# A fused decoder layer: which engine turns the scan's x, the norm's roots and the attention probabilities

## What was changed

- VectorE turns the first two of a group's four x tiles in blocks of 32x32 (`x_turn`, 16 instructions a group, at the end of the group's own units and the start of the next); TensorE still turns the other two. ScalarE takes the SiLU of the first two tiles earlier and apart.
- VectorE turns the norm's roots in blocks of 32x32 (`root_rows`, 16 instructions a group). GpSimd then scales the gated norm in two multiplications of 128x1024 (`y_scale`), which VectorE did before.
- The logits of the two query blocks are packed by a maximum from three column blocks into two, so that exponentials, normalization and transposes handle two (4 transposes for a pair of heads). After ScalarE's copy GpSimd multiplies by two masks to spread them into three again (`att_masks`). The steps of the attention stand in other units.

```diff
+            def y_scale(k):
+                po.wait_ge(y_rt, k + 1)
+                out = acts[:, ds(k * 4, 4), :]
+                po.tensor_tensor(out, y[:], ysum[:, None, :].to_broadcast([P, 4, SEQ]), ALU.mult)
+                po.drain()
+                po.tensor_tensor(out, out, pcol("ssm_norm", k * 4, 4)[:, :, None].to_broadcast([P, 4, SEQ]),
+                                 ALU.mult).then_inc(y_kept, 1)
...
+            def att_masks(h, i):
+                po.wait_ge(pt_kept, h * 4 + (i + 1))
+                p = pT[:, i % 2].rearrange("p (j c n) -> p j c n", j=2, c=3)
+                po.tensor_tensor(p[:, :, 2, :], p[:, :, 1, :], triu[:, None, :].to_broadcast([P, 2, P]), ALU.mult)
+                po.tensor_tensor(p[:, :, 1, :], p[:, :, 1, :], strict[:, None, :].to_broadcast([P, 2, P]),
+                                 ALU.mult).then_inc(pt_ready, 1)
...
+                ve.tensor_tensor(lg[:, i, :, P:2 * P], lg[:, i, :, P:2 * P], lg[:, i, :, 2 * P:3 * P], ALU.max)
+                ve.drain()
                 mx = pairs(S[:, 0, :])
-                ve.tensor_reduce(mx[:, :, 0:1], lg[:, i, :, 0:P], op=ALU.max, axis=AX.X)
-                ve.tensor_reduce(mx[:, :, 1:2], lg[:, i, :, P:3 * P], op=ALU.max, axis=AX.X)
+                ve.tensor_reduce(mx[:, :, :, None], packed(i), op=ALU.max, axis=AX.X)
...
-                ve.tensor_tensor(lg[:, i, :, 0:P], lg[:, i, :, 0:P], r[:, :, 0:1].to_broadcast([P, 2, P]), ALU.mult)
-                ve.tensor_tensor(lg[:, i, :, P:3 * P], lg[:, i, :, P:3 * P], r[:, :, 1:2].to_broadcast([P, 2, 2 * P]),
+                ve.tensor_tensor(packed(i), packed(i), pairs(S[:, 5, :])[:, :, :, None].to_broadcast([P, 2, 2, P]),
                                  ALU.mult).then_inc(probs_ready, 1)
...
+            def x_turn(g, q):
+                if q == 0:
+                    ve.wait_ge(sx_ready, g + 1)
+                src = sv[q * B32:(q + 1) * B32, 0:2, :].rearrange("p i (c n) -> p i c n", c=TT)
+                for j in range(P // B32):
+                    dst = xd[j * B32:(j + 1) * B32, :, 0:2 * P].rearrange("p c (i n) -> p i c n", i=2)
+                    ve.transpose(dst[:, :, :, q * B32:(q + 1) * B32], src[:, :, :, j * B32:(j + 1) * B32])
...
-                ve.tensor_copy(rb[:], rstd[:, :, None].to_broadcast([P, TT, P])).then_inc(y_spread, 1)
-
-            def ssd_scale(k):
-                ve.wait_ge(y_rt, k + 1)
-                for i in range(4):
-                    last = ve.scalar_tensor_tensor(out=acts[:, ds(k * 4 + i, 1), :].rearrange("p a n -> p (a n)"),
-                                                   in0=y[:, i, :], scalar=pcol("ssm_norm", k * 4 + i),
-                                                   in1=ps[:, M + 3, 0:SEQ], op0=ALU.mult, op1=ALU.mult)
-                last.then_inc(y_kept, 1)
+                ve.tensor_copy(rb[:, :, 0:B32], rstd[:, :, None].to_broadcast([P, TT, B32]))
+                ve.drain()
+
+            def root_rows(j):
+                dst = ysum[j * B32:(j + 1) * B32, :].rearrange("p (t n) -> p t n", t=TT)
+                for q in range(P // B32):
+                    last = ve.transpose(dst[:, :, q * B32:(q + 1) * B32], rb[q * B32:(q + 1) * B32, :, 0:B32])
...
                 for j in range(2):
-                    for c in range(3):
-                        o = (3 * j + c) * P
-                        last = pe.transpose(ps[:, M + 2 + o // 512, o % 512:o % 512 + P],
-                                            lg[:, i, j, c * P:(c + 1) * P], ident[:])
+                    for c in range(2):
+                        o = (2 * j + c) * P
+                        last = pe.transpose(ps[:, M + 2, o:o + P], lg[:, i, j, c * P:(c + 1) * P], ident[:])
...
                 for c in range(TT):
-                    for i in range(4):
+                    for i in range(2, 4):
                         last = pe.transpose(ps[:, M + 1 + c, i * P:(i + 1) * P], sv[:, i, c * P:(c + 1) * P], ident[:])
...
-            def turn_root(k):
-                pe.wait_ge(y_spread, k + 1)
-                for t in range(TT):
-                    last = pe.transpose(ps[:, M + 3, t * P:(t + 1) * P], rb[:, t, :], ident[:])
-                last.then_inc(y_rt, 1)
```

More of the change, by code:

```diff
@@ L248, in build @@
                                                           sem("probs_turned"), sem("pt_ready"))
-        pv_done, attn_out = sem("pv_done"), sem("attn_out")
+        pt_kept, pv_done, attn_out = sem("pt_kept"), sem("pv_done"), sem("attn_out")
         sv_ready, z_scaled, rows_landed, rows_used = sem("sv_ready"), sem("z_scaled"), sem("rows_landed"), sem("rows_used")
@@ L253, in build @@
         decay_ready, x_turned, g_ready = sem("decay_ready"), sem("x_turned"), sem("g_ready")
+        sx_ready = sem("first_x_ready")
         y_done, y_skipped, y_gated, y_squared = sem("y_done"), sem("y_skipped"), sem("y_gated"), sem("y_squared")
         y_summed, y_meaned, y_mean_ready, y_rstd = sem("y_summed"), sem("y_meaned"), sem("y_mean_ready"), sem("y_rstd")
-        y_spread, y_rt, y_kept = sem("y_spread"), sem("y_rt"), sem("y_kept")
+        y_rt, y_kept = sem("y_rt"), sem("y_kept")
         ah_ready, al_ready = sem("ah_ready"), sem("al_ready")
@@ L427, in y_root @@
                 po.tensor_tensor(rstd[:], ssum[:], neghalf[:], ALU.pow).then_inc(y_rstd, 1)
-            with po.Fori(0, G) as g:
+            def y_scale(k):
[5 more added lines that the diff above has]
+                                 ALU.mult).then_inc(y_kept, 1)
+            with po.Fori(0, G - 1) as g:
                 y_root(g)
+                y_scale(g)
             def k_static(h):
@@ L449, in _ @@
             q_scaled_in(1, B, J_X + 1)
+            y_root(G - 1)
+            y_scale(G - 1)
+            att_masks(0, 0)
             with po.Fori(1, KVH) as h:
                 q_scaled_in(0, B, h + J_Q)
+                att_masks(h - 1, 1)
                 po.wait_ge(scores_done, h * 4)
                 k_static(h)
+                att_masks(h - 1, 2)
                 q_scaled_in(1, A, h + J_Q)
+                att_masks(h - 1, 3)
                 po.wait_ge(pv_done, h * 4)
                 v_static(h)
+                att_masks(h, 0)
+            for i in range(1, 4):
+                att_masks(KVH - 1, i)
             root(2)
@@ L543, in att_exps @@
                 for j in range(2):
[L544 to L547, removed]
+                    for b in range(2):
+                        n = 2 * j + b
+                        act.activation(lg[:, i, j, b * P:(b + 1) * P], lg[:, i, j, b * P:(b + 1) * P], ACT.Exp,
+                                       bias=S[:, 1, n:n + 1], accum_out=S[:, 3, n:n + 1])
                 act.activation(S[:, 2, :], S[:, 2, :], ACT.Exp).then_inc(exps_done, 1)
@@ L551, in att_turned @@
                 act.wait_ge(probs_turned, h * 4 + (i + 1))
-                act.activation(pT[:, i % 2], ps[:, M + 2:M + 4, :].rearrange("p b n -> p (b n)")[:, 0:6 * P],
-                               ACT.Copy).then_inc(pt_ready, 1)
+                act.activation(pT[:, i % 2].rearrange("p (j n) -> p j n", j=2)[:, :, 0:2 * P],
+                               ps[:, M + 2, :].rearrange("p (j n) -> p j n", j=2), ACT.Copy).then_inc(pt_kept, 1)
             def att_keep(h, i):
@@ L592, in silu_conv, with silu_first_x @@
                 act.wait_ge(conv_done, k * 3 + 3)
-                act.activation(sv[:].rearrange("p a n -> p (a n)"), cv[:].rearrange("p a n -> p (a n)"),
-                               ACT.Silu).then_inc(sv_ready, 1)
+                act.activation(sv[:, 2:6, :], cv[:, 2:6, :], ACT.Silu).then_inc(sv_ready, 1)
+            def silu_first_x(g):
+                act.wait_ge(conv_done, g * 3 + 2)
+                if not (isinstance(g, int) and g == 0):
+                    act.wait_ge(y_skipped, g)
+                act.activation(sv[:, 0:2, :], cv[:, 0:2, :], ACT.Silu).then_inc(sx_ready, 1)
             def silu_gate(k):
@@ L648, in group @@
                         conv_start(g * 3 + 3, ((2, g * 4 + 2), (3, g * 4 + 3)))
+                    if u == 16:
+                        silu_first_x(g)
                     body(u)
@@ L775, in _ @@
                     att_side(KVH - 1, u)
-                elif u < 11:
+                elif u < 15:
                     att_side(KVH, u - 8, newer=False)
-                    if u > 8:
+                    if u in (9, 10):
                         attn_hi(u - 9)
[L780 to L786, removed]
+                    if u in (12, 14):
+                        act.drain()
+                        attn_hi(u // 2 - 4)
                 merge_gates(0, u)
@@ L1041, in pairs, with packed @@
                 return t.rearrange("p (j b) -> p j b", b=2)
+            def packed(i):
+                return lg[:, i, :, 0:2 * P].rearrange("p j (b n) -> p j b n", b=2)
             def att_logits(h, i):
@@ L1069, in att_probs @@
                 ve.drain()
-                r = pairs(S[:, 5, :])
```

(85 more changed lines are left out.)

## The program it belongs to

```python
# scan, by chunks of 128 tokens; x has 512 channels per group
y_diag = jnp.einsum('bclgn,bcsgn->bcgls', cc, bc) ...   # with decay and x * dt
y = y + d_skip[:, None] * xh
y = y * silu(z)
y = y * lax.rsqrt(jnp.mean(y * y, axis=-1, keepdims=True) + NORM_EPS)   # per group
y = y.reshape(b, s, D_INNER) * ssm_norm_w
...
# attention, by blocks of 128 queries and the 256 keys of the block before and the block itself
valid = (dist >= 0) & (dist < WINDOW) & (key_pos >= 0)
logits = jnp.where(valid, scores + bias, -jnp.inf)
probs = pexp / (jnp.sum(pexp, axis=-1, keepdims=True) + jnp.exp(sink - m))
```

## The kernel as it stood

| quantity | value |
|---|---|
| time, median of 3 runs | 1914.79 us |
| the profiled execution's own time | 1913.35 us |
| its span | 1911.6 us |
| TensorE matmul busy | 1900.9 us (99%), 9499 instructions |
| VectorE busy | 1401.7 us (73%) |
| ScalarE busy | 1056.1 us (55%) |
| GpSimd busy | 65.6 us (3%), 90 instructions |
| chain that ended last | TensorE 99%, nothing else over 0% |
| mean DMA rate | 189 GB/s |

### One profiled run, no edit

One profiled execution on the slowest core, in us unless ns is written; L12 is line 12 of the kernel. 1 busy time (PEld: TensorE's weight loads), 2 busy tenths in 40 slices (PEclk: granted clock), 3 DMA queues, 4 the chain that ended last, 5 costly groups with the idle time before them and its releaser, 6 DMA issues.

```text
span 1911.6 us, 27092 instructions
## 1 busy us (share of the span) xinstructions
PE 1900.9 (99%) x9499; PEld 1590.6 (83%) x9499; DVE 1401.7 (73%) x1863; ACT 1056.1 (55%) x1434; POOL 65.6 (3%) x90
## 2 busy tenths in 40 slices
PE   9999999999999999999999999999999999999998
PEld 7888888888888878888888888888888888888886
DVE  6787788777868975655554778799899998964544
ACT  6566765677557764444344445456555556544443
POOL 1000000000001100000000000000100000000000
PEclk9999999999999999999999999999999999999999
DMA  7666666666655437666666665666666666665654
GB/s 249 199 188 180 194 190 194 189 173 200 197 158 140 132 122 216 191 198 188 196 194 191 195 233 176 205 191 188 196 187 197 195 192 193 199 211 194 195 191 142
DMA packets 249848, 361.54 MB, mean 189 GB/s; under 512 B 13168, under 2 KB 127920, under 8 KB 248368
## 3 DMA queue, kind: packets, MB, share of 16 engines
q1 hardware_dynamic: 249776, 360.59, 62.3%
HBM read 358.38 MB, written 2.16 MB: 189 GB/s over the span
## 4 chain that ended last, share of the span: by engine, by line
PE 99%; issue 0%; DMA 0%; ACT 0%; DVE 0%; SPq 0%; POOLq 0%; POOL 0%; DVEq 0%; ACTq 0%
PE ps L1490 22%; PE ps L1491 22%; PE ps L1492 22%; PE ps L1505 19%; PE ps L1507 9%; PE ps L1703 1%; PE ps L1631 1%; PE ps L1644 1%; PE ps L1655 0%; PE ps L1704 0%; PE ps L1692 0%; PE ps L1547 0%; PE ps L1582 0%; PE ps L1656 0%; PE ps L1688 0%
## 5 line engine op out<-in xcount | busy, mean ns | idle before, releaser
L906 DVE TENSOR_TENSOR lo<-raw,hi 128x1024 fp32r<-128x1024 f32 x652 | 813.7, 1251 | 404.3 <-ACT hi L473 396.0
L473 ACT ACTIVATE hi<-raw 128x1024 fp32r<-128x1024 f32 x652 | 685.7, 1056 | 618.6 <-PE ps L1492 545.0
L1505 PE MATMUL ps<-uHL,hi 128*128 128x512 f32 x1536 | 546.4, 400 | 0.0
L1507 PE MATMUL ps<-uHL,lo 128*128 128x256 f32 x1536 | 429.5, 280 | 0.0
L1490 PE MATMUL ps<-hi,uHL 128*128 128x512 f32 x992 | 387.4, 391 | 0.6 <-DVE lo L913 0.6
L1492 PE MATMUL ps<-hi,uHL 128*128 128x512 f32 x992 | 386.1, 389 | 0.0
L1491 PE MATMUL ps<-lo,uHL 128*128 128x512 f32 x992 | 386.0, 389 | 0.0
L1505 PEld LDWEIGHTS ps<-uHL,hi 128*128 128x128 f32 x1536 | 288.4, 188 | 72.6 <-issue 5.4
L1507 PEld LDWEIGHTS ps<-uHL,lo 128*128 128x128 f32 x1536 | 289.7, 189 | 0.0
L1490 PEld LDWEIGHTS ps<-hi,uHL 128*128 128x128 f32 x992 | 186.3, 188 | 39.2 <-DVE lo L913 0.8
L1492 PEld LDWEIGHTS ps<-hi,uHL 128*128 128x128 f32 x992 | 186.2, 188 | 38.7
(11 more groups left out here) (204 smaller groups left out, 1754.1 us busy)
## 6 DMA issues: line engine op xcount, KB each, us to landing
raw<-w_in SPq DMA_DIRECT2D x261, 512.0 KB, 4.3
raw<-w_ffn_in SPq DMA_DIRECT2D x176, 512.0 KB, 4.1
raw<-w_ffn_out SPq DMA_DIRECT2D x88, 512.0 KB, 4.3
raw<-w_ssm_out SPq DMA_DIRECT2D x64, 512.0 KB, 4.3
raw<-w_attn_out SPq DMA_DIRECT2D x32, 512.0 KB, 4.2
raw<-w_o SPq DMA_DIRECT2D x32, 512.0 KB, 4.4
rows_b<-cum_rows SPq DMA_DIRECT2D x8, 1024.0 KB, 6.4
x_tok<-x SPq DMA_DIRECT2D x8, 256.0 KB, 5.7
```

The costliest lines, as they stand in the source:

```text
L473: act.activation(hi[:, s % SLOTS, :], raw[:, s % SLOTS, :], ACT.Copy).then_inc(hi_ready, 1)
L906: ve.tensor_tensor(lo[:, s % SLOTS, :], raw[:, s % SLOTS, :], hi[:, s % SLOTS, :].bitcast(F32), ALU.subtract).then_inc(lo_ready, 1)
L1505: pe.matmul(ps[:, pair + c, :], w_hi, uHL[:, kk].rearrange("p a n -> p (a n)"), start=kk == 0, stop=False)
L1507: last = pe.matmul(ps[:, pair + c, 0:SEQ], w_lo, uHL[:, kk, 0, :], start=False, stop=kk == k - 1)
```

## A guess before measuring

TensorE was taken to bound the kernel: of 11.6 us of transposes removed, 10 us were counted, less 1.5 us for VectorE's bursts and the attention's added steps, giving 1906 us, range 1902 to 1913 us.

## On the chip

Change in run time: +0.73%.

The kernel became slower: 1927.88 us (median of 6 runs, 1926.81 to 1928.71) against 1913.94 us (6 runs), a ratio of 1.0073 with a 95% interval of 1.0063 to 1.0083. The profiled execution took 1927.77 us, its span is 1926.1 us.

A forecast was written before the change was run, and what follows sets the result against it.

The forecast's parts named there:

- 10 us leave TensorE: Scan and attention: 80 transposes leave TensorE, 4.4 + 4.2 + 3.0 = 11.6 us of busy time, counted as 10 us for overlap.
- The x term: Scan groups: 32 of the 64 transposes of x leave TensorE, 0.130 us each, 4.2 us in all.
- VectorE stays within its idle time, near 95%: Scan groups: VectorE, busy 78 to 84%, has about 12 us idle a group of some 59 us and absorbs the added work.
- GpSimd slows VectorE by about 4 us a group: Scan groups: GpSimd's two multiplications of 128x1024 cost VectorE about 4 us a group while both run.
- The side on which the kernel could get slower: Scan groups: VectorE overruns its idle time by about 2 us each, `lo` comes late, about 1921 us; slower: chance 0.12.

## Review

### Why the prediction was wrong

The main cause: the change lengthened VectorE's work by about 10 us a scan group, and VectorE had 8.8 us of slack there. VectorE's list (the time of the scan stretch less its waits for other engines) grew from 52.5 to 62.6 us a group, above the 60.9 to 61.3 us that TensorE takes a group where it never waits, and the seven scan groups between two marks took 444.3 us instead of 429.0. Either scan part alone, with the attention part, fits: 1908.29 us with x and without the roots, 1911.55 us with the roots and without x, against 1913.77 us before. Only both together are slow. Added alone, x lengthens the list by 5.1 us and the roots by 3.2 us, 8.3 us in sum, which would still have fitted; together they lengthen it by 10.1 us: GpSimd's scaling then holds up VectorE's product of x (2.03 us instead of 0.68), and gaps before `lo` (VectorE's remainder of a weight slot) grow by 0.8 us. With GpSimd scaling only 32 of the 256 columns the seven groups took 431.3 us, so 13.0 of the 15.3 us lost came back.

The forecast was 1906 us, within 1902 to 1913, from three steps.

- **10 us leave TensorE: right in direction, too large.** The attention part alone gave 1.4 us (1912.41 against 1913.77), x gave another 4.1 us and the roots another 0.9 us when each was added to it, 6.3 us in all if nothing had stood in the way; the 0.9 us is small beside the spread of its runs (1910.62 to 1912.88, against 1911.92 to 1913.12). Busy time had given 4.4, 4.2 and 3.0 us. The x term held. Of the attention's transposes the 64 that were left take 0.164 us each (10.5 us), where the 96 took 0.136, so 2.6 us of busy time went and not 4.4; why only 1.4 us came out is not shown. The roots' two transposes, set between other matmuls, had cost less than they were busy: in the trace of the kernel with the attention part alone, two products with `lo` around one such pair start 0.57 us apart (221.57 and 222.14), where 0.35 is usual, so this pair takes about 0.22 us, and its busy time is 3.0 / 8 = 0.38. Eight such pairs would be 1.8 us; with the roots moved, TensorE's weight loads in the scan stretch waited 1.2 us for VectorE, where they had not before, and that may be the rest.
- **VectorE stays within its idle time, near 95%: this step failed.** It took all idle time as room, about 12 us a group from a busy share of about 80%. But VectorE's idle 82 us in the seven groups held only 61.3 us of waiting for other engines, 8.8 us a group; the other 3 us a group are gaps inside its own list, which the added work did not fill. With no room left VectorE was only 92% busy (406.85 of 444.3 us). And the addition was larger than the 8 us of the estimate (6 us of transposes, less 2 of scaling, plus 4 of slowing by GpSimd). The 32 transposes take 16 x 0.30 + 16 x 0.24 = 8.6 us, not 6. Less 1.7 us for the scaling that left, that is 6.9 us of the 10.1 (62.6 - 52.5). Of the other 3.2 us, 2.2 go when GpSimd scales only an eighth, and 0.8 are gaps before `lo` for which the profile names no other engine (9.3 us in the seven groups, 3.6 before).
- **GpSimd slows VectorE by about 4 us a group: right in kind, too large.** With only an eighth of the scaling left, VectorE's list fell by 2.2 us a group (62.6 to 60.4). This is what the two parts do to each other: turned by VectorE, x is multiplied from SBUF at the moment at which GpSimd scales, and the product takes 2.03 us instead of 0.68.

The side on which the kernel could get slower had been named with its mechanism and its size: VectorE overrunning by about 2 us a group, for 1921 us. (Its 17 us over seven groups are 2.4 us a group; seven times 2 would be 14.) Against the 426.0 us that the seven groups take with the attention and x parts alone, the whole change lost 18.3 us, 2.6 us a group. So this mechanism and nearly its size came true; the time still came out above 1921 us, mainly because what left TensorE was worth about 6 us and not 11. The failure was to give it 12 in 100 when the sum had set 8 us, with one duration that was too short, against 12 us that were not all free.

With GpSimd scaling an eighth, VectorE's list of 60.4 us was no longer than TensorE's 60.9, and the seven groups still took 431.3 us, 5.3 more than with x alone: here two engines with equal lists did not meet without loss. That VectorE's work comes in bursts, which four weight slots of lead did not even out, is the likely reason; no run varied the slots.

The clock fell too, but that is no part of the loss that shows. TensorE ran at its full 2.4 GHz in the scan before; after the change, right behind waits of 1.82 and 1.79 us for `lo`, two stretches of 3.3 us were granted little more than half (windows; the clock is the last column but two):

```profile
303.20:306.50 3.30, 3.30 (x13) 2.86 (x12) 2.74 (x5) 2.54 (x4) 0.00 (x0) 0.53 0.62 173
432.90:436.20 3.30, 3.30 (x13) 2.85 (x12) 2.56 (x6) 3.30 (x5) 0.00 (x0) 0.53 0.81 244
```

That is nearly all at the lower level of 1.2 GHz, and by itself it would be 2 x 3.3 x 0.47 = 3.1 us of TensorE's work. But VectorE sets the pace here, and it was not held up: around these two stretches it went from one `lo` to the sixth one after it in 21.46 and 21.45 us (300.24 to 321.70 and 428.90 to 450.35), and at the same place of its loop with the full clock in 21.66 us (171.10 to 192.76).

### What to carry to other kernels

When work moves from the engine that sets the pace to another, count the room there only from its waits for other engines in that stage, not from its idle share: here 61.3 of 82 idle us. Take each instruction's own duration for the sum, small block transposes above all, and add what the engines do to each other. When the sum comes near the room, move only the part that gives the most for each microsecond it adds; here x (4.1 us of time for 5.1 us a group on VectorE) fitted and the roots (about 0.9 us for 3.2) did not fit beside it.

### What the runs showed of the hardware

By its end times, a VectorE instruction with both inputs in SBUF does not run slower beside a GpSimd multiplication that was already under way: in this trace it stands until that one ends. Timeline of VectorE and of GpSimd in one group after the change (start, duration):

```profile
360.78 0.56 DVE L1179 TENSOR_TENSOR cbm<-ps,masks 128x384 f32<-128x384 f32 x1
361.25 2.26 DVE L1183 TENSOR_TENSOR xd<-xd,dtt 128x512 f32<-128x512 f32 x1
363.43 0.68 DVE L1183 TENSOR_TENSOR xd<-ps,dtt 128x512 f32<-128x512 f32 x1
364.27 2.08 DVE L937 TENSOR_TENSOR lo<-raw,hi 128x1024 fp32r<-128x1024 f32 x1 [0.15 <-issue]
...
359.63 3.33 POOL L434 TENSOR_TENSOR acts<-y,ysum 128x1024 f32 x1 [15.03 <-DVE ysum L1224]
363.20 2.07 POOL L436 TENSOR_TENSOR acts<-acts,par  x1 [0.23 <-issue]
```

GpSimd's first multiplication ends at 362.96, and `xd<-xd,dtt` ends 0.55 us later, at 363.51; alone it takes 0.68. The second ends at 365.27, and `lo` ends 1.08 us later; alone it takes 1.22. The two instructions with an input in PSUM (`cbm<-ps`, `xd<-ps`) took their usual 0.56 and 0.68 us beside the same multiplications. All seven groups in which GpSimd scales beside it are alike: `xd<-xd,dtt` takes 2.25 to 2.27 us. The Trainium skill, page "SBUF — State Buffer", section "SBUF: two separate sides", calls the ports that VectorE and GpSimd share an exclusive lock rather than shared bandwidth, taken by VectorE for two inputs in SBUF; this trace agrees, by the two ends above.

So the same product on VectorE, 0.68 us, became exposed to GpSimd because the change moved its input from PSUM to SBUF. Where TensorE turned x again and GpSimd still scaled, both products read PSUM and kept their 0.68 us beside the first multiplication (both in one row):

```profile
354.14 1.28 DVE L1178 TENSOR_TENSOR xd<-ps,dtt 128x512 f32<-128x512 f32 x2
...
352.52 3.33 POOL L434 TENSOR_TENSOR acts<-y,ysum 128x1024 f32 x1 [14.84 <-DVE ysum L1219]
```

There GpSimd held up other steps instead: the scaling of the convolution's input (`cs<-cs,rt`, both inputs in SBUF) took 0.95 us on average in the scan stretch, where 0.69 is usual.
